# Delta scan of a two-layer mixer: the running inverse kept in a PSUM bank, the last level on 64x64 blocks

## The edit

The inverse is no longer kept in SBUF with a subtraction at each level. `start_inverse` puts the identity (a bf16 product) and the masked part of A, now scaled by minus beta, into a PSUM bank; the second product of each level is added to that bank. VectorE transposes straight from the bank, and ScalarE copies the bank to SBUF (`inverse_out`), where the next second product reads it. Level 5 has one product in place of two. Level 6 works on the one 64x64 block that is left, and VectorE transposes one 32x32 block per head ahead of it. The first mask of a pair is made by GpSimd. `keys_by_queries` of the next pair stands at level 5. The transposes of the mLSTM's output (`yA`) stand behind the first pair's matrices. The four stores of the states are issued by SyncE's queue ahead of a weight load that waits for the scan, and no longer by GpSimd's.

```diff
-    u += tm("zb") + [("yA", t) for t in range(TILES)]
+    u += tm("zb")
...
+        AQ = ARG.rearrange("p n c -> p (n c)")[:, 0:256].rearrange("p (h v) -> p h v", h=HEADS)
+        FIRST = (slice(0, 64), slice(64, P))
+        THEN = (slice(64, P), slice(0, 64))
+
+        def inverse_started(j, d):
+
+            return 7 * j if j and d == 0 else 7 * j + 1
+
+        def inverse_ended(j, d):
+
+            return 7 * j + 8 if j + 1 < TILES and d == 0 else 7 * j + 7
...
                 if item == ("wout", 0, 1):
                     for d in range(2):
-                        sp.wait_ge(dl_xt[d], TILES)
+                        sp.wait_ge(dl_done[d], 1)
+                    sp.dma_start(outs[2][0, 0].rearrange("d h k v -> k (d h) v"), SM[:, 0]).then_inc(states_stored, 16)
+                    sp.dma_start(outs[5][0, 0].rearrange("d h k v -> k (d h) v"), SD[:, 0]).then_inc(states_stored, 16)
+                    sp.dma_start(outs[3][0, 0].rearrange("d h k -> k (d h)"), NS[:, 0],
+                                 allow_slow_non_contiguous=True).then_inc(states_stored, 16)
+                    sp.dma_start(outs[4][0, 0].rearrange("d h -> h d"), MV[0:4, 1:14:7],
+                                 allow_slow_non_contiguous=True).then_inc(states_stored, 16)
+                    for d in range(2):
+                        sp.wait_ge(dl_xs[d], 7 * TILES)
...
+            def first_mask(j, d):
+
+                pool.wait_ge(dl_at[d], j + 1)
+                if j:
+                    pool.wait_ge(dl_p1[d], 6 * j - 2)
+                pool.tensor_tensor(CM[d][0], AT[d], mask(C_LEV[d]), ALU.mult).then_inc(dl_cm[d], 1)
+
             def level_mask(j, n, d):
 
-                if n == 1:
-                    pool.wait_ge(dl_at[d], j + 1)
-                if j or n > 2:
+                if n == 2:
+                    pool.wait_ge(dl_p2[d], inverse_started(j, d))
+                elif j or n > 2:
                     pool.wait_ge(dl_p1[d], 6 * j + n - 2)
                 pool.tensor_tensor(CM[d][n % 2], AT[d], mask(C_LEV[d] + n), ALU.mult).then_inc(dl_cm[d], 1)
...
+            for d in range(2):
+                first_mask(0, d)
             for j in range(TILES):
-                for n in range(1, 7):
+                for n in range(1, 6):
                     for d in range(2):
                         level_mask(j, n, d)
                     if n == 4:
                         for d, s in DURING[j]:
                             weighted_values(d, s)
-                        if j == 1:
-                            for d in range(2):
-                                pool.wait_ge(dl_done[d], 1)
-                            pool.dma_start(outs[2][0, 0].rearrange("d h k v -> k (d h) v"), SM[:, 0]).then_inc(states_stored, 16)
-                            pool.dma_start(outs[5][0, 0].rearrange("d h k v -> k (d h) v"), SD[:, 0]).then_inc(states_stored, 16)
-                            pool.dma_start(outs[3][0, 0].rearrange("d h k -> k (d h)"), NS[:, 0],
-                                           allow_slow_non_contiguous=True).then_inc(states_stored, 16)
-                            pool.dma_start(outs[4][0, 0].rearrange("d h -> h d"), MV[0:4, 1:14:7],
-                                           allow_slow_non_contiguous=True).then_inc(states_stored, 16)
+                if j + 1 < TILES:
+                    for d in range(2):
+                        first_mask(j + 1, d)
...
             def first_product(j, n, d):
                 act.wait_ge(dl_p1[d], 6 * j + n)
-                act.activation(P1S[d], by_head(PS[:, 2 * d, :]), ACT.Copy).then_inc(dl_p1s[d], 1)
+                if n < 6:
+                    act.activation(P1S[d], by_head(PS[:, 2 * d, :]), ACT.Copy).then_inc(dl_p1s[d], 1)
+                else:
+                    act.activation(P1S[d][THEN[d], :, 0:64], by_head(PS[THEN[d], 2 * d, :])[:, :, 0:64], ACT.Copy)\
+                        .then_inc(dl_p1s[d], 1)
+
+            def inverse_out(j, n, d):
+
+                act.wait_ge(dl_x[d], 6 * j + n + 1)
+                act.activation(XT[d, PAIRS[j]], by_head(PS[:, 2 * d + 1, :]), ACT.Copy).then_inc(dl_xs[d], 1)
+
+            def last_block_out(j, d):
+                act.wait_ge(dl_p2[d], inverse_ended(j, d))
+                act.activation(XT[d, PAIRS[j]][FIRST[d], :, THEN[d]], by_head(PS[FIRST[d], 2 * d, :])[:, :, 64:P], ACT.Copy)\
+                    .then_inc(dl_xs[d], 1)
...
+            for t in range(TILES):
+                act.wait_ge(ya_done, t + 1)
+                act.activation(HT[:, 0:4, t * P:(t + 1) * P], by_head(PS[:, t % 4, :]), ACT.Copy).then_inc(ya_out, 1)
+            for d in range(2):
+                inverse_out(0, 0, d)
             for j in range(TILES):
                 for n in range(1, 7):
                     for d in range(2):
                         first_product(j, n, d)
+                    if n in (4, 5) and j + 1 < TILES:
+                        decay_exp(j + 1, n - 4)
+                    for d in range(2):
+                        if n < 6:
+                            inverse_out(j, n, d)
+                        else:
+                            last_block_out(j, d)
                     if n == 1:
                         for d, s in DURING[j]:
                             if s:
                                 query_part(d, s)
-                    if n == 4 and j + 1 < TILES:
-                        for d in range(2):
-                            decay_exp(j + 1, d)
+                if j + 1 < TILES:
+                    for d in range(2):
+                        inverse_out(j + 1, 0, d)
...
-                    i = stt(AT[d][:, h, :], QD[d, t][:, h, :], v4(BETA)[:, d, s, h:h + 1], PS[:, 4, h * P:(h + 1) * P],
+                    i = stt(AT[d][:, h, :], QD[d, t][:, h, :], v4(NBETA)[:, d, s, h:h + 1], PS[:, 4, h * P:(h + 1) * P],
                             ALU.mult, ALU.mult)
                 done(i, dl_at[d])
-                done(tt(XT[d, t], AT[d], mask(C_LEV[d]), ALU.mult))
-                done(tt(XT[d, t], mask(C_ID), XT[d, t], ALU.subtract))
 
             def decayed_queries(j, d):
                 dve.wait_ge(dl_kq, j + 1)
                 q = QD[d, PAIRS[j]]
                 done(tt(q, q, by_head(PS[:, 5, :]), ALU.mult), dl_qd[d])
 
-            def turned(d, t):
-
-                done(dve.transpose(XI[d], XT[d, t]), dl_x[d])
-
-            def level(j, n, d):
-
-                x = XT[d, PAIRS[j]]
-                dve.wait_ge(dl_p2[d], 6 * j + n)
-                if n < 6:
-                    done(tt(x, x, by_head(PS[:, 2 * d + 1, :]), ALU.subtract))
+            def last_block(j, d):
+
+                if j:
+                    dve.wait_ge(dl_p1[d], 6 * j)
+                done(dve.tensor_copy(AQ[FIRST[d]], AT[d][FIRST[d], :, THEN[d]]))
+
+            def turned(j, n, d):
+
+                dve.wait_ge(dl_p2[d], 7 * j + n + 1 if n else inverse_started(j, d))
+                x = by_head(PS[:, 2 * d + 1, :])
+                if n < 5:
+                    done(dve.transpose(XI[d], x), dl_x[d])
                 else:
-                    done(tt(x, x, by_head(PS[:, 2 * d + 1, :]), ALU.subtract), dl_xt[d])
-                if n < 5:
-                    turned(d, PAIRS[j])
-                elif n == 5:
-                    done(tt(XI[d], XI[d], by_head(PS[:, 2 * d, :]), ALU.subtract), dl_x[d])
+                    a, b = ((0, 32), (96, 64))[d]
+                    done(dve.transpose(XI[d][b:b + 32, :, a:a + 32], x[a:a + 32, :, b:b + 32]), dl_x[d])
...
             for d in range(2):
                 scaled_decay(0, d)
-                turned(d, PAIRS[0])
             for d in range(2):
+                turned(0, 0, d)
+            for d in range(2):
+                last_block(0, d)
                 decayed_queries(0, d)
             dve.wait_ge(gate_scaled, TILES)
             for j in range(TILES):
-                for n in range(1, 7):
-                    if n == 6 and j + 1 < TILES:
-                        for d in range(2):
-                            dve.wait_ge(dl_p1[d], 6 * j + 6)
-                            turned(d, PAIRS[j + 1])
+                for n in range(1, 6):
                     for d in range(2):
-                        level(j, n, d)
+                        turned(j, n, d)
                     if n == 1:
                         for d, s in DURING[j]:
                             if s:
@@ -1701,12 +1742,14 @@
                         for d, s in DURING[j]:
                             state_out(d, s)
                             rows_of_y(d, s)
-                    elif n == 5 and j + 1 < TILES:
-                        for d in range(2):
-                            scaled_decay(j + 1, d)
-                    elif n == 6 and j + 1 < TILES:
-                        for d in range(2):
-                            decayed_queries(j + 1, d)
+                    elif j + 1 < TILES:
+                        scaled_decay(j + 1, n - 4)
+                if j + 1 < TILES:
```

(100 more changed lines are left out.)

## The program it belongs to

```python
def _delta_scan(q, k, v, log_a, beta, s0):
    ...
    def step(s, xs):
        qj, kj, vj, gj, bj = xs
        G = jnp.cumsum(gj, axis=-1)
        decay = jnp.exp(jnp.where(tri, G[..., :, None] - G[..., None, :], -jnp.inf))
        kb = kj * bj[..., None]
        a_mat = jnp.where(strict, jnp.einsum('bhik,bhjk->bhij', kb, kj) * decay, 0.0)
        rhs = jnp.concatenate([vj * bj[..., None], kb * jnp.exp(G)[..., None]], axis=-1)
        sol = lax.linalg.triangular_solve(eye + a_mat, rhs, left_side=True, lower=True)
        v_new = sol[..., :dv] - jnp.einsum('bhlk,bhkv->bhlv', sol[..., dv:], s)
        o = (jnp.einsum('bhlk,bhkv->bhlv', qj * jnp.exp(G)[..., None], s)
             + jnp.einsum('bhij,bhjv->bhiv', jnp.einsum('bhik,bhjk->bhij', qj, kj) * decay, v_new))
        g_end = G[..., -1:]
        s_new = (jnp.exp(g_end)[..., None] * s
                 + jnp.einsum('bhlk,bhlv->bhkv', kj * jnp.exp(g_end - G)[..., None], v_new))
        return s_new, o
```

## Baseline

| what | number |
|---|---|
| time of the profiled execution / its span | 1977.03 / 1975.2 us |
| share of the span busy: TensorE, VectorE, ScalarE, GpSimd | 83%, 36%, 22%, 15% |
| 541 to 750 us (most of the scan) | TensorE busy 161.4 us of 209 |
| from the first level's first product to the last level-6 subtraction | 538.9 to 769.5 us |
| TensorE's first waits of 0.5 us and more in the scan | 4.59 us until 538.93, 2.21 us until 543.23 |
| VectorE at a pair's start, each direction: L1601 / L1604 / L1605 | 1.12 / 0.69 / 1.64 us |
| GpSimd, a mask (L845), alone | 1.27 us |
| GpSimd, issuing the four stores of states, at 610.07 us | 0.97 + 0.90 + 0.89 + 0.61 us |
| a bf16 product of 128x128 with 128x512 that starts a bank (L2154) | 0.38 us |
| a float32 product of 128x128 with 128x512 (L2076), two records | 16 records in 7.13 us |
| transposes of the mLSTM's output (L2218, then part of the ScalarE copies' wait), at 526.72 us | 2.35 us, and 1.04 us of wait |

### One profiled run, no edit

One profiled execution on the slowest core, in us unless ns is written; L12 is line 12 of the kernel. 1 busy time (PEld: TensorE's weight loads), 2 busy tenths in 40 slices (PEclk: granted clock), 3 DMA queues, 4 the chain that ended last, 5 costly groups with the idle time before them and its releaser, 6 DMA issues. The chain is left out here.

```text
span 1975.2 us, 19959 instructions
## 1 busy us (share of the span) xinstructions
PE 1629.6 (83%) x7304; PEld 1030.1 (52%) x7313; DVE 702.8 (36%) x1333; ACT 433.3 (22%) x961; POOL 295.8 (15%) x362
## 2 busy tenths in 40 slices
PE   3899989998888678796899952999999995999960
PEld 0564884665477677334444421335887563444420
DVE  0101356245456566565101107112444463110106
ACT  1311110133222222111111113214555110111111
POOL 1000100000244332112211014000000131111014
PEclk9999798999989899997899985999899985999985
DMA  9223301422100001527499947542000243899943
GB/s 289 86 90 124 139 1 43 130 86 86 43 1 22 1 1 44 197 102 283 143 343 335 335 169 192 176 156 101 1 1 7 101 161 108 282 326 330 334 177 101
DMA packets 124390, 278.65 MB, mean 141 GB/s; under 512 B 18244, under 2 KB 18456, under 8 KB 124176
## 3 DMA queue, kind: packets, MB, share of 16 engines
q1 hardware_dynamic: 107376, 216.91, 31.3%
q0 software_dynamic: 15680, 56.40, 9.1%
q10 hardware_dynamic: 1248, 4.19, 0.6%
HBM read 244.64 MB, written 32.84 MB: 140 GB/s over the span
## 5 line engine op out<-in xcount | busy, mean ns | idle before, releaser
L2439 PE MATMUL PS<-SLOTS,Z 128*128 128x512 f32 x576 | 262.8, 610 | 27.6 <-DMA SLOTS<-in_w_down 23.2
L2230 PE MATMUL PS<-SLOTS 128*128 128x128 f32 x1112 | 152.4, 294 | 52.7 <-DVE SLOTS L1614 36.8
L2439 PEld LDWEIGHTS PS<-SLOTS,Z 128*128 128x128 f32 x576 | 109.6, 195 | 160.8 <-issue 158.4
L2066 PE MATMUL PS<-HT,SLOTS 128*128 128x320 f32 x640 | 174.7, 434 | 0.0
L2230 PEld LDWEIGHTS PS<-SLOTS 128*128 128x128 f32 x1112 | 140.8, 204 | 62.3 <-DVE SLOTS L1614 44.0
L2066 PEld LDWEIGHTS PS<-HT,SLOTS 128*128 128x128 f32 x640 | 120.9, 190 | 51.8 <-issue 1.7
L2370 PE MATMUL PS<-SLOTS,HT 128*128 128x512 f32 x320 | 141.3, 599 | 1.3 <-ACT HT L1406 1.3
L2458 PE MATMUL PS<-SLOTS,Z 128*128 128x512 f32 x288 | 130.2, 595 | 4.4 <-DVE Z L1871 4.4
L1867 DVE TENSOR_TENSOR Z<-Z,PS 128x256 f32<-128x256 f32 x36 | 15.2, 421 | 285.9 <-ACT Z L1289 285.9
L2076 PE MATMUL PS<-SLOTS,HT 128*128 128x512 f32 x240 | 109.8, 616 | 3.8 <-issue 3.8
L2513 PE MATMUL PS<-SLOTS,HT 128*128 128x512 f32 x240 | 107.5, 602 | 0.0
(11 more groups left out here) (388 smaller groups left out, 2295.8 us busy)
## 6 DMA issues: line engine op xcount, KB each, us to landing
SLOTS<-in_w_mod SPq DMA_DIRECT2D x24, 2048.0 KB
SLOTS<-in_w_gate SPq DMA_DIRECT2D x36, 1024.0 KB
SLOTS<-in_w_up SPq DMA_DIRECT2D x36, 1024.0 KB
SLOTS<-in_w_down SPq DMA_DIRECT2D x36, 1024.0 KB
expert_rows<-Z SPq DMA_DIRECT2D x36, 512.0 KB, 12.5
SLOTS<-in_w_in_even SPq DMA_DIRECT2D x8, 2048.0 KB
SLOTS<-in_w_qkv_odd SPq DMA_DIRECT2D x3, 2048.0 KB
h_rows<-Z POOLq DMA_DIRECT2D x10, 512.0 KB, 7.3
```

What stands on the lines that cost most here:

```text
L2066: i = pe.matmul(b[:, 0:320], w[:, k, m * P:(m + 1) * P], HT[:, k, 320 * h:320 * h + 320], start=(k == 0), stop=(k == KT - 1))
L2230: i = pe.matmul(o[:, h * P:(h + 1) * P], lhsT[:, h, :], rhs[:, h, :], start=True, stop=True)
L2439: x = pe.matmul(PS[:, 2 + u, :].rearrange("p (m c) -> p m c", m=2), XGT[:, u, k, :], w[:, :, k, :], start=(k == 0), stop=(k == KT - 1))
```

## Measured

The kernel now needs 3.1% less time.

The changed kernel took 1914.82 us in the median of four executions (1911.47 to 1919.96), the kernel before, beside it, 1976.78 us (1972.9 to 1982.57): a ratio of 0.9685, 95% interval 0.9663 to 0.9708. That is 62 us less, where 42 were forecast; the time lies under the range of 1922 to 1956 us. The profiled execution took 1911.47 us, with a span of 1909.6 us and a mean granted clock of 0.913 (0.907 before).

A forecast was written before the change was run, and what follows sets the result against it. TensorE was taken as busiest in the delta scan (161.4 of 209 us), the rest mostly waits for VectorE. Savings of 15, 24, 2, 4 and 1 us sum to 46, less 4 for returning waits: 1937 us, range 1922 to 1956.

The forecast's parts named there:

- 15 us for the levels: Delta scan, five tile pairs: about 1 us less a level over some 23 levels, several already filled, taken as 15 us.
- a level without extra work: Repeats every 5.11 us; without VectorE's subtractions its cycle should become TensorE's four groups of products, about 4.1 us.
- already filled by other products: Several of some 23 levels in the scan were held to have TensorE's waits filled, so the saving was 15 us.
- the removed product of level 5: Level 5's second product goes and level 6 shrinks, counted in the stretch between pairs, taken to 10.5 us.
- Between the pairs: Level 5 to the next pair's level 1: from 16.7 to 10.5 us, 6 us less, four times, 24 us.
- The low clock: Between pairs, TensorE runs slowly after waiting 4.86 us for VectorE: 32 records in 6.72 us.
- 4 us for waits that would return on ScalarE: In the scan, ScalarE's copies queue behind the exponentials, so waits return; 4 us taken off the gain.
- both directions taking turns behind ScalarE: ScalarE's fixed order gives 7.4 us a level at 23 levels, 53 us added, near 2001 us; slower had chance 0.03.
- The start: Before the first pair: 3.4 us of transposes moved into TensorE's waits of 4.6 and 2.2 us, subtractions dropped; 4 us.
- the last pair: End of the scan, behind the fifth tile pair's levels: 2 us saved.
- The stores' place: Stores leave GpSimd, where their issue took 3.4 us ahead of a mask: 1 us saved.

## Review

### Why the prediction was wrong: right mechanism, a third of the gain missed

The change made the kernel 62 us faster (1976.78 to 1914.82 us, ratio 0.9685). **The main cause is that VectorE left TensorE's path in the delta scan, in the levels and between the pairs.** Before, TensorE waited 36.8 us in 37 pieces for VectorE's transposes; after, 0.3 us in one. With one subtraction of 0.69 us put back ahead of each transpose of levels 1 to 4, as dead work, the kernel took 1937.5 us, 22.7 more. With the scaled decays and the start of the next inverse put back on VectorE behind level 5 it took 1931.7 us, 16.8 more. A third part is work that TensorE no longer has: level 5 used to make two products per direction, and with the dropped one alone put back, the stretch from the scan's start to the first output tile grew by 7.6 us (the whole time by 13.4 us, the rest of it outside the scan and unexplained). In the traces the three give back 22.6, 18.5 and 7.6 us up to the first output tile, of 61.6.

**The prediction took 15 us for the levels; they gave 25.7.** This is the step that failed. It saw rightly that a level without extra work would fall from 5.11 to about 4.1 us (4.04 measured). It then took less for the others, because their waits were "already filled by other products". They were not. The extra products are issued between a level's first and second products, while TensorE's wait for VectorE stands between the second products and the next level's first ones. So it was there at every level: from level 3 to 4 of the first pair, with the next pair's matrices in it, 7.11 us became 5.83, as much as in a light level. With the dead subtraction each of the three middle pairs lost 4.3 to 4.4 us and the first 4.5; by the prediction's view the middle ones, where most levels carry extra products, should have lost much less. From level 1 to level 4 the fifteen intervals saved 1.07 to 1.40 us each, 18.8 in all; level 4 to level 5 saved 6.9 over the five pairs, 4.5 of it a product that was dropped.

**The prediction put the removed product of level 5 into the stretch between the pairs only.** Half of its time lay before VectorE's first operation of level 5, which marks the end of the levels: put back, it cost 0.9 us ahead of this mark in each pair, 4.5 us in all, and 0.9 us behind it in each pair but the third. TensorE's busy time from level 1 to level 5 fell by 10.3 us over the five pairs (117.8 to 107.5), its idle time by 15.4 (19.1 to 3.6, rounded). The busy part is not all work: 4.5 us are this product, and 5.7 came back with the dead subtractions, which add no product but split TensorE's groups (eight records alone take 1.16 us, sixteen together 2.05).

**Between the pairs 24 us were forecast, six for each of four changes; 27.3 came.** The first was put at 10.5 us and took 8.47. Three of them gave 8.2, 7.3 and 7.1 us, the one before the fourth pair 4.6. There GpSimd first waits for the squares of the first output tile, and the masks stand behind that in its order, in both kernels; TensorE waited 10.7 us before and 7.0 after. With that one GpSimd operation moved behind the masks of level 2 the stretch fell from 19.3 to 10.3 us and the kernel took 1903.8 us, 11 under the changed one. The prediction did not look at this pair by itself. In the second and the fourth change TensorE still waits 1.2 us for VectorE, which scales the next pair's queries late; before, it had no such wait.

**The low clock came with the long waits.** The prediction named it (32 records in 6.72 us after a wait of 4.86) and priced it within the 6 us. In the levels, with waits of 0.3 to 0.7 us, the granted clock was 0.99 to 1.00 before the change too. Before, the granted clock was 0.79 to 0.82 over each stretch between pairs; after, 1.00 in three of them and 0.82 in the one before the fourth pair, with the wait of 7.0 us, and 1.00 there too once that wait was taken away. The Trainium skill, TensorE: Matmul & The Clock Gate, section "What's actually happening", says that the clock has two states, 1.2 and 2.4 GHz, and falls to the lower one after idleness; these traces agree: 16 records of 128x128 took 3.75 us right behind the wait of 7.0 us, and 2.35 in the same place once the wait was gone. There the low clock had cost TensorE 2.1 us of busy time (12.31 to 10.17) beside the 6.9 us of the wait. How much of the 27.3 us is clock was not separated. One stretch of the run with the start on VectorE lost 4.5 us at a clock of 1.00, so the chain costs without it too.

**The prediction deducted 4 us for waits that would return on ScalarE.** Hardly any did. ScalarE went from 60 copies of 0.6 us in the scan to 110 and still waited for TensorE or VectorE ahead of most; TensorE's only wait for it in the levels and between the pairs was one of 0.4 us. The outcome that the prediction named as its strongest loss, both directions taking turns behind ScalarE at 7.4 us a level, did not occur: a light level takes 4.04 us, and TensorE's rows follow each other without a gap.

**The start gave 6.3 us for 4 forecast, the last pair 2.8 for 2.** Of the last pair's 2.8, level 5's product is 0.9; the rest, and the start, stand in the traces alone, and no run took them apart. The stores' place can be read from the traces too: in the pair in which they were issued, level 4 to level 5 took 7.23 us before, against 6.67 in the other pairs but the last, and 5.57 after in all four. That is 0.6 us, for 1 forecast.

What stays open: the three runs that put work back add up to 48.7 us of 61.6 in the traces. In the levels they give back 27.3 us, 1.6 more than was gained. Of the rest, 6.3 us lie at the start, 1.9 at the end and about 5.8 between the pairs, where level 6 on smaller blocks and the clock are argued only; 4.3 us of what the start on VectorE cost come from the third change of pair, where the kernel before was held by GpSimd's order.

The bank is read by VectorE and by ScalarE in between the products that add to it. The Trainium skill, PSUM — Partial Sum Buffer, section "The four PSUM rules", says that the hardware allows a synchronised read of a partial sum in the middle of a group. This kernel reads behind semaphores, after each level's four products, of which only the last carries the stop flag, and the next level adds on top. The traces price it: a transpose from the bank took 717 ns on average, one from SBUF 711.

### What to carry to other kernels

Ask where in the cycle a wait stands before calling it filled: products that are issued on the other side of an operation fill nothing, however many they are. When an engine's operation is taken off a cycle that repeats, price every repetition with the full difference between the two limits (here 5.11 to 4.04 us), and look at each boundary between the repetitions by itself, since one of them may be held by another engine's order. Products that are made anyway can add in PSUM and so replace a subtraction in SBUF. Here that cost no product more in the levels, two short ones per direction to start each bank (0.4 and 1.0 us), and 50 more copies of 0.6 us and 20 short ones, for which ScalarE had room.

### What the runs showed of the hardware that was not expected

VectorE's subtraction from the identity, with two inputs in SBUF, took 1.64 us in most places of the kernel before and 0.69 us in the one change of pair in which GpSimd had no mask to make at that moment; GpSimd's mask beside it took 1.77 us instead of 1.27. These lines are from the timeline before, of the second and of the third change of pair.

```profile
623.55 1.77 POOL L845 TENSOR_TENSOR SLOTS<-SLOTS,CST 128x512 f32<-128x512 f32 x1 [5.17 <-PE PS L2230]
...
624.24 1.64 DVE L1605 TENSOR_TENSOR SLOTS<-CST,SLOTS 128x512 f32<-128x512 f32 x1
...
671.85 0.69 DVE L1605 TENSOR_TENSOR SLOTS<-CST,SLOTS 128x512 f32<-128x512 f32 x1
```

The Trainium skill, SBUF — State Buffer, section "SBUF: two separate sides", says that a VectorE operation with both inputs in SBUF and GpSimd's reads exclude each other; these lines agree. By this reading GpSimd's masks lengthened the very chain that TensorE waited for, by 0.95 us for each direction, and the change removed that as well; no run took it by itself.
